# Order of two early loads in a one-core decoder step: pooling weights after the vectors, pooling state before the last tokens' second piece

## What was changed

SyncE issues the pooling weights after the vectors and the router (both are issued by `load_vectors`) and not ahead of them. ScalarE issues the pooling state's rows before the last 16 prompt rows and not after them.

```diff
             sp.dma_start(xin[META:META + NS, 2, :], x_sample.rearrange("b t d -> (b t) d")).then_inc(x_landed[2], 16)
+            load_vectors()
             sp.dma_start(poolw[:], pool_w[0].rearrange("g (c p) e -> p g c e", p=P)).then_inc(poolw_landed, 16)
-            load_vectors()
             for i in range(NJ):
...
             act.dma_start(xin[0:META, 0, :], meta).then_inc(x_landed[0], 16)
+            act.dma_start(spool[0:SB * PCTX, :], state_pool[0].rearrange("b j d -> (b j) d")).then_inc(spool_landed, 16)
             act.dma_start(xin[0:META, 2, :], x_prompt[0, 2 * P - META:SEQ, :]).then_inc(x_landed[2], 16)
-            act.dma_start(spool[0:SB * PCTX, :], state_pool[0].rearrange("b j d -> (b j) d")).then_inc(spool_landed, 16)
```

## The computation

```python
def pool_mixer(x, prev, pos0, w, scale):
    T = x.shape[1]
    ext = jnp.concatenate([prev.astype(x.dtype), x], axis=1)   # prev: 15 rows before x
    cs = jnp.cumsum(ext.astype(jnp.float32), axis=1)
    cs0 = jnp.pad(cs, ((0, 0), (1, 0), (0, 0)))
    pos = pos0 + jnp.arange(T)
    ...
    for g, wg in enumerate(POOL_WINDOWS):                      # (2, 4, 8, 16)
        lo, hi = g * POOL_GROUP, (g + 1) * POOL_GROUP
        s = cs0[:, 16:16 + T, lo:hi] - cs0[:, 16 - wg:16 - wg + T, lo:hi]
        cnt = jnp.minimum(pos + 1, wg).astype(jnp.float32)[None, :, None]
        diffs.append(s / cnt - xf[..., lo:hi])
    y = jnp.einsum('btgc,gce->btge', jnp.stack(diffs, axis=2), w).reshape(x.shape)
    return y * scale, ext[:, -15:]
```

## The kernel as it stood

| | |
|---|---|
| time, median of 3 runs | 1229.29 us (1227.47 to 1233.86) |
| profiled execution: time, span | 1228.05 us, 1226.1 us |
| TensorE matmul busy | 1193.5 us (97%) |
| VectorE busy | 966.0 us (79%) |
| ScalarE busy | 806.2 us (66%) |
| moved by DMA | 346.26 MB, mean 282 GB/s |
| mean granted TensorE clock | 0.998 of full speed |

### Its profile

How to read it: one execution, slowest core, us unless ns; L and a number is a source line. 1 busy time by engine, 2 the same in 40 slices (tenths; PEclk the granted TensorE clock), 3 DMA queues, 4 the chain that set the end, 5 groups by cost and what they waited for, 6 DMA issues and landing times.

```text
span 1226.1 us, 16159 instructions
## 1 busy us (share of the span) xinstructions
PE 1193.5 (97%) x6567; PEld 1035.1 (84%) x6567; DVE 966.0 (79%) x887; ACT 806.2 (66%) x867; POOL 37.2 (3%) x77
## 2 busy tenths in 40 slices
PE   7999999999998999999999999999999999999996
PEld 6899999989997877888888888888888888888885
DVE  5687444458898679888889879888888888888887
ACT  3736564435697477777777768768777777777772
POOL 3000000000000000010000000001001001001000
PEclk9999999999999999999999999999999999999999
DMA  9254544443283469999999999999999999999991
GB/s 248 89 166 144 172 141 157 149 138 104 66 299 112 147 223 361 370 350 376 386 363 380 376 367 351 388 374 362 386 373 356 393 368 344 393 376 346 395 359 51
DMA packets 171533, 346.26 MB, mean 282 GB/s; under 512 B 7059, under 2 KB 59635, under 8 KB 171419
## 3 DMA queue, kind: packets, MB, share of 16 engines
q1 hardware_dynamic: 168515, 335.34, 76.5%
q0 software_dynamic: 2736, 9.19, 3.0%
q10 hardware_dynamic: 199, 0.62, 0.2%
HBM read 336.87 MB, written 10.44 MB: 283 GB/s over the span
## 4 chain that ended last, share of the span: by engine, by line
PE 90%; DVE 7%; ACT 1%; DMA 1%; issue 1%; ACTq 0%; POOLq 0%; POOL 0%; DVEq 0%
PE bank L1348 39%; PE bank L1372 20%; PE bank L1183 19%; PE bank L1214 6%; DVE cacc L1637 3%; PE bank L1357 2%; PE bank L1168 1%; PE bank L1107 1%; DVE w_lo L1454 1%; DMA spool<-in_state_pool_dram 1%; PE bank L1145 1%; DVE sg L1534 1%; DVE cacc L1658 0%; DMA xg_rows<-rows_dram,row_in 0%; PE bank L1280 0%
## 5 line engine op out<-in xcount | busy, mean ns | idle before, releaser
L1454 DVE TENSOR_TENSOR w_lo<-raw,w_hi 128x2048 fp32r<-128x2048 f32 x309 | 704.0, 2290 | 163.6 <-ACT w_hi L777 162.5
L777 ACT CAST w_hi<-raw 128x2048 fp32r<-128x2048 f32 x309 | 589.0, 1916 | 247.3 <-PE bank L1348 80.6
L1348 PE MATMUL bank<-w_hi,xg_hi 128*128 128x512 f32 (+1 forms) x768 | 292.6, 381 | 0.1
L1348 PE MATMUL bank<-w_lo,xg_hi 128*128 128x512 f32 (+1 forms) x768 | 288.9, 376 | 0.0
L1348 PE MATMUL bank<-w_hi,xg_lo 128*128 128x512 f32 (+1 forms) x768 | 288.9, 376 | 0.0
L1183 PE MATMUL bank<-x_hi,w_hi 128*128 128x304 f32 (+1 forms) x544 | 165.7, 305 | 5.8 <-DVE x_lo L1541 3.7
L1348 PEld LDWEIGHTS bank<-w_hi,xg_lo 128*128 128x128 f32 x768 | 144.4, 188 | 29.1
L1348 PEld LDWEIGHTS bank<-w_hi,xg_hi 128*128 128x128 f32 x768 | 144.4, 188 | 28.0 <-issue 0.2
L1348 PEld LDWEIGHTS bank<-w_lo,xg_hi 128*128 128x128 f32 x768 | 144.5, 188 | 27.8
L1183 PE MATMUL bank<-x_hi,w_lo 128*128 128x304 f32 (+1 forms) x544 | 164.1, 302 | 0.0
L1183 PE MATMUL bank<-x_lo,w_hi 128*128 128x304 f32 (+1 forms) x544 | 163.9, 301 | 0.0
(11 more groups left out here) (245 smaller groups left out, 1072.5 us busy)
## 6 DMA issues: line engine op xcount, KB each, us to landing
raw<-in_moe_w_gate_dram SPq DMA_DIRECT2D x88, 1024.0 KB, 7.1
raw<-in_moe_w_up_dram SPq DMA_DIRECT2D x88, 1024.0 KB, 7.4
raw<-in_moe_w_down_dram SPq DMA_DIRECT2D x88, 1024.0 KB, 7.5
raw<-in_conv_w_dram SPq DMA_DIRECT2D x12, 1024.0 KB, 5.2
raw<-in_ffn_w_gate_dram SPq DMA_DIRECT2D x11, 1024.0 KB, 5.4
raw<-in_ffn_w_up_dram SPq DMA_DIRECT2D x11, 1024.0 KB, 5.3
raw<-in_ffn_w_down_dram SPq DMA_DIRECT2D x11, 1024.0 KB, 4.9
sums_dram<-acc SPq DMA_DIRECT2D x3, 512.0 KB, 3.7
```

What stands on the lines that cost most here:

```text
L777: act.copy(w_hi[t % HIGH][:], raw[raw_slot(t)][:]).then_inc(hi_ready, 1)
L1348: done = pe.matmul(bank[:, 0:w], x[:, f, :], m[:, c, :], start=(f == 0 and k == 0), stop=(f == KC - 1 and k == 2))
L1454: dve.tensor_tensor(w_lo[raw_slot(t)][:], raw[raw_slot(t)][:], w_hi[t % HIGH][:], ALU.subtract).then_inc(split_ready, 1)
```

## A guess before measuring

The prediction took TensorE's unbroken chain in the first 40 us, through the state's rows to the pooling matmuls, as the bound. Minus 0.4 us for the state plus 0.4 us of weight wait gave no change: 1229.3 us, range 1226.0 to 1233.5.

## Measured

Change in run time: +0.51%.

The changed kernel took 1237.92 us (median of 9 runs, 1235.83 to 1238.85); the ratio to the kernel before is 1.0051, 95% interval 1.0028 to 1.0074. The forecast was 1229.3 us, between 1226.0 and 1233.5.

What follows compares the result with a forecast made beforehand.

Steps and rivals of the forecast that it cites:

- A start moved by some time moves the end by about that time, and nothing larger is in reach.: First 40 us, unbroken TensorE chain: end shifts as the start does; TensorE idled only 1.06 us before the state's transposes.
- The state's rows landing 1 to 2 us earlier: Start of kernel: state's 480 KB ahead of 64 KB, without 1024 KB of weights beside them, land earlier than 10.84 us.
- The net of minus 0.4 us for the start of the state's transposes: Before the state's transposes: at most 1.06 us gained, about 0.6 paid back; between minus 1 and plus 0.7 us.
- a payback of 0.6 us: Last tokens' second piece now comes last in its queue; its 0.57 us of transposes can't run while the state is awaited.
- The weights landing near 17.3 us, a near miss: Pooling weights behind vectors and router, wanted at 17.5 to 17.9 us: 0 to 1 us of wait, 0.4 in the middle.
- The way to a slower end: Weights one 1024 KB load later, near 24 us; pooling matmuls onward start 6.5 us later, 1236 us; slower by over 0.5%: 0.08.
- The time before was read as one number with a spread of 6.4 us: Whole kernel: no change expected, 1229.3 us, set beside earlier runs that spread over 6.4 us.

## Afterwards

### Why the prediction was wrong

The main cause of the outcome is the rate of TensorE at the start of the kernel. With the state's 480 KB issued ahead of the last prompt rows, the second block of prompt rows lands at 8.7 us and no longer at 7.6. TensorE, which has just transposed the first block, then idles for 1.90 us (0.41 before), and after that runs its transposes, band matmuls and first pooling matmuls at half rate until about 28.6 us (an estimate: the 2.05 us lost among the 24 pooling matmuls are eight of them at 0.51 us in place of 0.256, from 24.47 us on), where before it rose to full rate near 8.7 us in the profiled execution. That costs 5.7 us in the band stretch and 2.05 us in the first pooling matmuls, with 0.88 us of later start. Filling the idle time of the changed kernel with seven matmuls whose results nobody uses brought it from 1237.92 to 1228.22 us; making TensorE idle there in the kernel before, with no load moved, brought all ten runs to 1235.9 us or more.

Point by point:

- "A start moved by some time moves the end by about that time, and nothing larger is in reach." This is the step that failed. It took the durations of the trace as fixed. The start moved by 0.88 us, but the length of the band stretch depends on what TensorE did just before it: 12.71 us in place of 6.99.
- The state's rows landing 1 to 2 us earlier: they landed at 9.9 us and not at 10.84. Even this 1 us is not clear of the spread: they landed at about 9.8 to 10.8 us in four traces with every load in its old place, and at 9.7 to 10.1 us in three with the state's rows first. The pooling weights, which were to be out of their way, were issued at 7.13 us, 2.8 us before the state's rows had landed. Above all, the forecast counted what this load gains and what the small piece behind it loses, and not what it takes from the second prompt block, in the other queue, which landed 1.1 us later. The block's transposes stand ahead of everything the forecast looked at. The Trainium skill, page "DMA: Bandwidth & Descriptors", section "Queues, rings and completion order", has each DMA engine take turns between the queues that have work; the second block's landing agrees with it (8.6 to 8.8 us in the three traces with the state's rows first, 7.0 to 7.7 us in the five others).
- The net of minus 0.4 us for the start of the state's transposes, between minus 1 and plus 0.7: it was plus 0.88, for the reason just told. The last rows' piece, which the forecast blamed for a payback of 0.6 us, landed at 10.2 us (2.00 plus 8.2), while TensorE was still transposing the second block.
- The weights landing near 17.3 us, a near miss: they landed at 16.7 us, 0.6 us earlier than it said. No wait came of it: in the changed kernel the pooling matmuls began long after, and with only the weights moved they landed at about 16 us and the pooling matmuls began at 17.05 us.
- The way to a slower end was sought in weights that come a whole load late. The time it named (1236 us) was near the truth by luck, since that mechanism did not occur.
- The time before was read as one number with a spread of 6.4 us. It was two groups, 7.8 us apart in their medians. The change removed the lower one; against the upper one it lost little, 1237.9 against 1236.3 us. So the measured ratio depends on how many executions of the kernel before fell into each: over all 53 their mean is 1232.6 us, that of the changed kernel 1237.4, 0.4% more.

On the clock, the Trainium skill's page "TensorE: Matmul & The Clock Gate", section "What's actually happening", says that the slow level is the default and that activity lifts it; the two profiles of the kernel before agree (its first eight weight loads took 1.57 us in both, its third block's 0.57 us in one and 0.93 us in the other). It also says that the point of the rise varies from run to run of one kernel; the kernel before shows this, with a rise near 8.7 us in one profile and among the pooling matmuls, which began at 23.51 us, in the other. Where it has activity lift the level, the changed kernel differs, and the measurement decides: TensorE shows no idle time from 8.77 us on, and its matmuls stay at half rate through 15.7 us of transposes and band matmuls, up to the pooling matmuls.

What stays open: why in the kernel before an idle time of 0.41 us ended in a rise near 8.7 us and one of 0.74 us in none, whether its length alone decides there or also the moment at which the first transposes began (5.63 and 5.38 us), whether the idle time itself counts or the work missing from it, as the filling changes both, and why two of ten runs with the weights moved alone were high (no trace of these was taken).

### What to carry to other kernels

A wait early in a kernel can cost many times its own length when it interrupts the work that brings TensorE to its full rate: here 1.5 us more of idle time cost over 8. Before moving a load ahead, look at which transfer of another queue it delays, and what TensorE does while that is awaited. When the times of a kernel fall into two groups, take a profile of each before forecasting a change, and compare groups, not medians of a few runs. A wait that cannot be moved can be filled with matmuls whose results nobody uses; the kernel itself does so at a later place (24 instructions of `keep_busy`, 282.88 us in the changed kernel), and not at this one.

### What the runs showed of the hardware

- The granted clock of the windows stood at 1.00 in stretches where matmuls took about twice their time (11 to 18 us: a pair of band matmuls 1.17 us in place of 0.59, and 28 instructions in place of 41). At the start of these executions the rate has to be read from equal instructions.
- Behind the interruption the half rate lasted, in the changed kernel, through 15.7 us in which TensorE was never idle (8.77 to 24.47 us); the rise came among the 24 pooling matmuls in every profile that had it late (they took 7.15 to 8.71 us in place of 6.14).
- A second, shorter loss of rate, 1.3 to 1.5 us, sits at different places in three of the eight profiles: in the changed kernel in the convolution's matmuls (55.55 for 54.25 us, granted clock 0.79 in 285 to 290 us), with the weights moved alone in the dense down matmuls (73.58 for 72.05 us), with the interruption made in the dense up matmuls (149.59 for 148.33 us). In the changed kernel it stands just behind an idle time of 1.83 us, but the kernel before idled 1.83 us at the same place and lost nothing, so that idle time alone does not explain it. The loss can account for part of the spread within each group; it is too small for the 7.8 us between them.
